# A two-layer decoder trunk: clearing moved, a pad of 64 bytes, an earlier transpose, and another way back for the last expert's rows

## The chip, the cores and the metric

The kernel runs on one core of one Trainium2 chip. The metric is the device time of one execution in microseconds. A core has five engines, each with its own instruction queue: TensorE (PE, with its weight loads as PEld), VectorE (DVE), ScalarE (ACT), GpSimd (POOL) and SyncE (SP). They wait for each other by semaphores. DMAs are issued from the queues of SP and POOL and carried out by 16 DMA engines that both share.

## What is computed

A batch of one sequence of 256 tokens, 1024 wide, goes through two layers, all in float32. After each half of a layer comes a LayerNorm of `alpha * x + f(x)`.

```python
for l in range(DEPTH):                       # DEPTH = 2
    if l % 2 == 0:
        h = even_mixer(x, ...)               # attention (8 heads) and Mamba-2 mixer (16 heads)
    else:
        h = odd_mixer(x, ...)                # dilated attention, 16 heads
    x = layer_norm(ALPHA * x + h, ln_mix_g[l], ln_mix_b[l])
    if l % 2 == 0:
        f = swiglu(x, ffn_w_in[e], ffn_w_down[e])          # 1024 -> 2 x 2816 -> 1024
    else:
        f = moe_swiglu(x, moe_router[e], moe_w_in[e], moe_w_down[e])
    x = layer_norm(ALPHA * x + f, ln_ffn_g[l], ln_ffn_b[l])
```

`moe_swiglu` gives each token to its 2 best of 8 experts (1024 -> 2 x 3584 -> 1024 each) and adds the two results, weighted by the softmax of the two router values.

## The kernel before

**Three products for one.** TensorE multiplies in `float32r`. To keep float32's accuracy each operand is cut into a high part (ScalarE rounds it, L567 for weights) and a low part (VectorE subtracts, L854), and `mm3` (L1370 through `mm`) makes three matmuls: high with high, high with low, low with high. The weights come in units of 128 x 2048 numbers, 1 MB each: SP loads a unit into one of six buffers `raw` (L391), ScalarE and VectorE cut it, TensorE uses it in 12 matmuls of 512 columns (24 where both token tiles use it, 48 of 256 columns in some phases). `lo_done` counts units cut, `w_used` units used. Cut units lie in three slots of `w_hi` and `w_lo`; in the experts six slots turn, three of them in `w_hi`/`w_lo`, three in `spare`.

**Memory.** Tiles are laid out one behind another. `arena` is a plain stretch of 17200 words per partition that is carved up by hand; `spare` starts at the same address as `arena` and covers its first 12288 words, which are free while experts run. Behind it lie, at word 12288, `gb` (gain and bias of the next LayerNorm) and `x_slot`/`y_slot` at 15360. The sum of the widths of all tiles puts `w_hi`, `w_lo` and `t_hi` at multiples of 128 bytes, and `arena` and `spare` at 159296 bytes, a multiple of 64 but not of 128.

**The order** is written out by hand, one program for each engine. GpSimd's program issues the parameter loads, among them `gb` anew for each of four LayerNorms (L527, L528, then L532, L533 in a loop over three), and clears `rows_by_slot`, a table in HBM of 17 x 128 rows of 4 KB, by one DMA out of a zeroed piece of the arena (L524). It waits there for nothing that comes late: the clear is issued just ahead of the parameters of LayerNorm 0 (L527, L528). `layer_norm(n, ...)` is VectorE's: per tile of 128 tokens and half of the columns an addition and L931, then L933, L935, after a wait for `gb` L939, L942, and L946 for both halves. VectorE cuts one weight unit between the two tiles of LayerNorm 0. TensorE transposes each tile when it is normalized (`turn_x`, L1396).

**The experts.** The rows of x are scattered by GpSimd (L541) to slots sorted by expert, 128 slots per run; 8 runs here. Each run takes 42 weight units: the hidden width 3584 is done in four steps of 1024, 1024, 1024 and 512 (`STEPS`). For step n, `up(0, n)` and `up(2, n)` make gate and value in PSUM, ScalarE's `silu(n)` and VectorE's `gate(n)` (L1304) combine them, TensorE's `turn(n)` transposes the result (L1815), ScalarE's and VectorE's `turned(n)` (L800, L1310) cut it into `gT_hi` and `gT_lo`, and `down(n)` multiplies it by the down weights. There is one pair `gT_hi`/`gT_lo` for all steps. ScalarE and VectorE run their cuts at most four units ahead (`cuts_until`); `cuts(k)` means: cut up to unit k + 4. `gathered()` prepares the next run's x. SP stores the run's output to `rows_by_slot` (L459) and loads the next x (L465). TensorE's order in a run is

```python
up(0, 3)
turn(2)
turn_slots()
up(2, 3)
down(2)
turn(3)
down(3)
```

**The end.** After the last run ScalarE copies its output to `y_slot` (L788), SP stores it (L475), GpSimd gathers for each token tile the rows of both experts into `y_tok` (L546, four gathers), VectorE adds them, weighted by `l1`, in `last_add` (L1349, L1352) inside LayerNorm 3, and SP writes the result (L488). The scaling of x by ALPHA (L1329) stands in the last run.

## Time and profile before

| | us |
|---|---|
| median of 3 runs | 1602.49 (1601.88 to 1602.73) |
| the profiled execution | 1603.83 |
| its span, first to last instruction | 1602.0 |
| TensorE busy | 1490.3 |
| VectorE busy | 1170.5 |
| ScalarE busy | 972.3 |
| GpSimd busy | 31.9 |

The prediction is made against the profiled execution and carried over to the median. In rows of the timeline the first number is the start from the span's beginning, the second the length, and what stands in brackets is the time that the engine was idle before, with what ended it.

### The profile page before, as it was taken

The page shows a single profiled execution, that of the slowest core. Times are in us where ns is not written, and L with a number is a line of the kernel's source. Part 1 is how long each engine was busy: PE and PEld are TensorE (multiplying, and loading weights), DVE is VectorE, ACT ScalarE, POOL GpSimd, SP SyncE. Part 2 cuts the span into 40 slices and gives each one's busy share as a digit, 9 for nine tenths or more (in the row PEclk, how much of TensorE's full clock was granted, in tenths as well). Part 3 has the DMA queues.
Part 4 walks back from the last instruction along what each step waited for, and adds up shares of the span by engine and source line. Part 5 has one row for each costly group of instructions (what it writes and reads, how often), then busy time and mean ns, then how long its engine had stood idle before and what let it go on. Part 6 is the DMA issues. An engine that isn't in the chain of part 4 may idle for free.

```text
span 1602.0 us, 20722 instructions
## 1 busy us (share of the span) xinstructions
PE 1490.3 (93%) x7793; PEld 1267.6 (79%) x7793; DVE 1170.5 (73%) x893; ACT 972.3 (61%) x791; POOL 31.9 (2%) x39
## 2 busy tenths in 40 slices
PE   7999929999899879999999999999999999999992
PEld 6898729999798768878878878878887887887881
DVE  4589635454654569887887887888898898898893
ACT  3565514343345528767767767767767777777670
POOL 2000100000000010000000000000000000000000
PEclk9999969999999979999999999999999999999997
DMA  9542476556354239999999999999999999999962
GB/s 329 180 152 83 151 305 197 171 189 204 133 199 137 85 132 367 392 374 348 393 371 347 393 362 357 388 363 351 404 367 343 401 365 344 400 365 357 389 261 92
DMA packets 153032, 462.12 MB, mean 288 GB/s; under 512 B 7423, under 2 KB 30015, under 8 KB 152992
## 3 DMA queue, kind: packets, MB, share of 16 engines
q1 hardware_dynamic: 147200, 440.24, 74.0%
q0 software_dynamic: 5792, 21.34, 3.9%
q8 instruction: 26, 0.43, 0.1%
q14 instruction: 14, 0.11, 0.0%
HBM read 444.71 MB, written 16.84 MB: 288 GB/s over the span
## 4 chain that ended last, share of the span: by engine, by line
issue 62%; PE 26%; DVE 6%; DMA 3%; ACT 2%; POOL 1%; SPq 0%; POOLq 0%; DVEq 0%; ACTq 0%
PE ps L1370 25%; DMA arena<-in_ln_mix_b_dram 2%; DMA raw<-in_even_w_in_dram 1%; DVE w_lo L854 1%; DVE stat L931 1%; DVE xn L939 1%; DVE xn L946 1%; ACT w_hi L567 0%; DVE xn L959 0%; PE ps L1460 0%; DMA arena<-rows_by_slot,rows 0%; ACT arena L602 0%; DVE t_lo L860 0%; ACT arena L623 0%; POOL rows_by_slot L541 0%
## 5 line engine op out<-in xcount | busy, mean ns | idle before, releaser
L854 DVE TENSOR_TENSOR w_lo<-raw,w_hi 128x2048 fp32r<-128x2048 f32 x240 | 539.9, 2287 | 82.3 <-ACT w_hi L567 82.3
L567 ACT ACTIVATE w_hi<-raw 128x2048 fp32r<-128x2048 f32 x240 | 450.7, 1914 | 128.5 <-PE ps L1370 126.0
L854 DVE TENSOR_TENSOR spare<-raw,spare 128x2048 fp32r<-128x2048 f32 x168 | 378.4, 2288 | 91.2 <-ACT spare L567 91.2
L1370 PE MATMUL ps<-spare,t_hi 128*128 128x512 f32 x1344 | 423.4, 396 | 11.9 <-DVE t_lo L1310 11.9
L1370 PE MATMUL ps<-w_hi,t_hi 128*128 128x512 f32 x872 | 345.7, 396 | 8.1 <-DVE t_lo L860 3.7
L567 ACT ACTIVATE spare<-raw 128x2048 fp32r<-128x2048 f32 x168 | 318.2, 1914 | 43.2 <-PE ps L1370 36.4
L1370 PE MATMUL ps<-w_hi,t_lo 128*128 128x512 f32 x872 | 341.9, 392 | 0.0
L1370 PE MATMUL ps<-w_lo,t_hi 128*128 128x512 f32 x872 | 341.9, 392 | 0.0
L1370 PEld LDWEIGHTS ps<-spare,t_hi 128*128 128x128 f32 x1344 | 250.6, 187 | 73.4 <-DVE w_lo L854 12.1
L1370 PE MATMUL ps<-spare,t_lo 128*128 128x512 f32 x672 | 265.1, 394 | 0.0
L1370 PE MATMUL ps<-t_hi,w_hi 128*128 128x256 f32 x672 | 194.4, 289 | 6.3 <-DVE w_lo L1069 3.1
L1370 PEld LDWEIGHTS ps<-w_hi,t_hi 128*128 128x128 f32 x872 | 164.8, 189 | 43.0 <-issue 6.0
L1370 PEld LDWEIGHTS ps<-w_hi,t_lo 128*128 128x128 f32 x872 | 164.7, 189 | 35.3
L1370 PE MATMUL ps<-t_lo,w_hi 128*128 128x256 f32 x672 | 192.6, 287 | 0.0
L1370 PE MATMUL ps<-t_hi,w_lo 128*128 128x256 f32 x672 | 192.4, 286 | 0.0
L1370 PEld LDWEIGHTS ps<-w_lo,t_hi 128*128 128x128 f32 x872 | 165.0, 189 | 33.5
L1370 PEld LDWEIGHTS ps<-spare,t_lo 128*128 128x128 f32 x672 | 125.9, 187 | 30.8
L1370 PEld LDWEIGHTS ps<-t_hi,w_hi 128*128 128x128 f32 x672 | 131.4, 196 | 8.3 <-DVE w_lo L1069 3.5
L1370 PEld LDWEIGHTS ps<-t_lo,w_hi 128*128 128x128 f32 x672 | 131.6, 196 | 0.4
L1370 PEld LDWEIGHTS ps<-t_hi,w_lo 128*128 128x128 f32 x672 | 131.4, 195 | 0.0
L800 ACT ACTIVATE t_hi<-ps 128x1024 fp32r<-128x1024 f32 (+1 forms) x32 | 29.4, 919 | 135.2 <-PE ps L1815 135.2
L1310 DVE TENSOR_TENSOR t_lo<-ps,t_hi 128x1024 fp32r<-128x1024 f32 (+1 forms) x32 | 34.9, 1091 | 59.9 <-ACT t_hi L800 59.4
(206 smaller groups left out, 855.9 us busy)
## 6 DMA issues: line engine op xcount, KB each, us to landing
raw<-in_moe_w_in_dram SPq DMA_DIRECT2D x224, 1024.0 KB, 7.3
raw<-in_moe_w_down_dram SPq DMA_DIRECT2D x112, 1024.0 KB, 8.0
raw<-in_ffn_w_in_dram SPq DMA_DIRECT2D x22, 1024.0 KB, 5.3
...
rows_by_slot<-arena POOLq DMA_DIRECT2D x1, 8704.0 KB, 35.4
...
```

What stands on the lines that cost most here:

```text
L567: act.activation(cut_hi[cut_slot(n)], raw[:, n % RAW, :], ACT.Copy).then_inc(hi_done, 1)
L800: act.activation(gT_hi[:, 0:STEPS[n]].rearrange("p (b s) -> p b s", b=banks), ps[:, 6:6 + banks, :], ACT.Copy).then_inc(aT_h, 1)
L854: dve.tensor_tensor(cut_lo[slot], raw[:, n % RAW, :], cut_hi[slot].bitcast(F32), ALU.subtract).then_inc(lo_done, 1)
L931: mine(dve.bn_stats(stat[:, t, half, :], xn[:, t, 512 * half:512 * half + 512]))
L939: mine(dve.scalar_tensor_tensor(out=xn[:, t, :], in0=xn[:, t, :], scalar=mv[:, t, 0:1], in1=gb[:, 0, :], op0=ALU.subtract, op1=ALU.mult))
L946: dve.scalar_tensor_tensor(out=xn[:, t, cols], in0=xn[:, t, cols], scalar=rstd[:, t, 2:3], in1=gb[:, 1, cols], op0=ALU.mult, op1=ALU.add). ...
L1310: dve.tensor_tensor(gT_lo[:, 0:STEPS[n]].rearrange("p (b s) -> p b s", b=banks), ps[:, 6:6 + banks, :], gT_hi[:, 0:STEPS[n]].rearrange("p ...
L1370: return pe.matmul(o, a, b, start=start, stop=True, skip_group_check=True)
```

## The change

It has four parts.

1. A tile `pad` of 64 bytes per partition ahead of `arena` and `spare`, which move from 159296 to 159360.
2. The clear of `rows_by_slot` is issued after LayerNorm 0 and the loads of the next parameters.
3. `turn(3)` stands after the first two of `down(2)`'s four units. The last step gets its own place for `gT_hi`/`gT_lo`; `cuts(40)` becomes `cuts(38)`, so that ScalarE and VectorE come to `turned(3)` two units earlier.
4. The last run's output no longer goes through HBM. During the last run GpSimd gathers the rows that the runs before have left (a token of the last run finds zeros there), one tile of 128 tokens at a time, and VectorE adds them in `weighted(t)`. `y_tok` is smaller and lies over `gb`, so the parameters of LayerNorm 3 are loaded after the second `weighted`. VectorE builds `Pm` for the last run, a matrix of zeros and ones of tokens by slots, and `rank[:, 3]`, the weights. When the output is in PSUM it is cut in two halves `y_hi` and `y_lo`, `Pm` is transposed, and TensorE puts the rows to their tokens by 8 matmuls of 512 columns. `last_add` is then one operation per half.

```diff
+        sb("pad", [P, 16])
...
-        y_tok = area(0, 2 * TT * D).rearrange("p (k t c) -> p k t c", k=2, t=TT)
+        y_tok = area(12288, 2 * D).rearrange("p (k c) -> p k c", k=2)
...
-        gT_hi = t_hi[:, D:2 * D]
+        gT_hi = [t_hi[:, D:2 * D]] * 3 + [t_hi[:, 2 * D:2 * D + 512]]
...
-            with sp.If(sp.value_load(runs[0:1, 0:1], min_val=NE, max_val=RUNS) > NE):
-                last_outputs(RUNS)
-            with sp.Else():
-                last_outputs(NE)
...
-            pool.wait_ge(set_up, 5)
-            pool.dma_start(slots.rearrange("(r p) c -> p r c", p=P), ...).then_inc(cleared, 16)
             pool.wait_ge(tr_hi, TR_BEFORE[3])
             pool.dma_start(gb[:, 0, :], everywhere(ln_mix_g[0], D)).then_inc(par_in, 16)
...
+                if n == 0:
+                    pool.wait_ge(set_up, 5)
+                    pool.dma_start(slots.rearrange("(r p) c -> p r c", p=P), ...).then_inc(cleared, 16)
...
-            pool.wait_ge(y_last, 16)
+            pool.wait_ge(y_ready, 1)
             for t in range(TT):
+                if t:
+                    pool.wait_ge(y_added, t)
                 for k in range(2):
...
+            pool.wait_ge(y_added, TT)
+            pool.dma_start(gb[:, 0, :], everywhere(ln_ffn_g[1], D)).then_inc(par_in, 16)
+            pool.dma_start(gb[:, 1, :], everywhere(ln_ffn_b[1], D)).then_inc(par_in, 16)
...
-            outputs(0)
+            act.wait_ge(w_used, unit.at(0))
+            for half in range(2):
+                act.activation(y_hi[:, 512 * half:512 * half + 512], ps[:, 4 + half, :], ACT.Copy).then_inc(yh, 1)
...
+            def weighted(t):
+                dve.wait_ge(y_back[t], 32)
+                settle()
+                mine(dve.scalar_tensor_tensor(out=xn[:, t, :], in0=y_tok[:, 0, :], scalar=l1[:, 7, t:t + 1], in1=xn[:, t, :], ...))
+                settle()
+                dve.scalar_tensor_tensor(out=xn[:, t, :], in0=y_tok[:, 1, :], scalar=l1[:, 6, t:t + 1], in1=xn[:, t, :], ...).then_inc(y_added, 1)
...
                 gate(2, cuts(28))
+                if last:
+                    weighted(0)
                 cuts(34)
                 turned(2)
+                if last:
+                    weighted(1)
                 gate(3, cuts(36))
                 gathered()
-                cuts(40)
+                cuts(38)
                 turned(3)
...
+            dve.wait_ge(pmT_ps, 1)
+            dve.tensor_copy(PmT, ps[:, 6, 0:SEQ]).then_inc(pmT_sb, 1)
+            for half in range(2):
+                dve.wait_ge(yh, half + 1)
+                dve.tensor_tensor(y_lo[:, cols], ps[:, 4 + half, :], y_hi[:, cols].bitcast(F32), ALU.subtract).then_inc(yl, 1)
...
-                down(2)
+                down(2, (0, 1))
                 turn(3)
+                down(2, (2, 3))
                 down(3)
+
+            pe.wait_ge(pm_sb, 2 * TT)
+            for t in range(TT):
+                ins = pe.transpose(ps[:, 6, t * P:t * P + P], Pm[:, t, :], ident)
+            ins.then_inc(pmT_ps, 1)
+            pe.wait_ge(pmT_sb, 1)
+            for t in range(TT):
+                for half in range(2):
+                    if t == 0:
+                        pe.wait_ge(yl, half + 1)
+                    mm(ps[:, 2 * t + half, :], PmT[:, t * P:t * P + P], y_hi[:, cols], start=True)
+                    mm(ps[:, 2 * t + half, :], PmT[:, t * P:t * P + P], y_lo[:, cols]).then_inc(sc_ps, 1)
```

GpSimd's order around LayerNorm 0, before (`rows_by_slot<-arena` is the clear; `in_ln_mix_b` the parameter that VectorE waits for):

```order
L521 DMA arena<-bias_by_distance 128x16x256
L522 MEMSET arena 128x4096
L524 DMA rows_by_slot<-arena 128x17x1024
L527 DMA arena<-in_ln_mix_g_dram 128x1024
L528 DMA arena<-in_ln_mix_b_dram 128x1024
L529 DMA rout<-in_moe_router_dram 128x8x8
L532 DMA arena<-in_ln_ffn_g_dram 128x1024
```

and now:

```order
L522 DMA arena<-bias_by_distance 128x16x256
L523 MEMSET arena 128x4096
L525 DMA arena<-in_ln_mix_g_dram 128x1024
L526 DMA arena<-in_ln_mix_b_dram 128x1024
L527 DMA rout<-in_moe_router_dram 128x8x8
L530 DMA arena<-in_ln_ffn_g_dram 128x1024
L531 DMA arena<-in_ln_ffn_b_dram 128x1024
L534 DMA rows_by_slot<-arena 128x17x1024
```

The clear has moved from ahead of the first two parameter loads to behind the next two.

TensorE's order at the end of a run, before. A row REGISTER_ALU of `arrive` begins a weight unit; rows with `con,arena` and x4 are turn(3):

```order
L1366 REGISTER_ALU
L1370 MATMUL ps<-spare,t_hi 128x512 x2
L1370 MATMUL ps<-spare,t_lo 128x512
...
L1813 REGISTER_ALU
L1815 MATMUL ps<-con,arena 128x128 x4
L1366 REGISTER_ALU
L1370 MATMUL ps<-spare,t_hi 128x512 x2
...
L1370 MATMUL ps<-w_hi,t_hi 128x512
```

and now:

```order
L1403 REGISTER_ALU
L1407 MATMUL ps<-w_hi,t_hi 128x512
L1407 MATMUL ps<-w_lo,t_hi 128x512
...
L1850 REGISTER_ALU
L1852 MATMUL ps<-con,arena 128x128 x4
L1403 REGISTER_ALU
L1407 MATMUL ps<-spare,t_hi 128x512 x2
L1407 MATMUL ps<-spare,t_lo 128x512
...
L1407 MATMUL ps<-w_hi,t_hi 128x512
```

The transposes stood between the last unit of `down(2)` and the first of `down(3)`, both read from `spare`; now they follow `down(2)`'s second unit, read from `w_hi`/`w_lo`, and three units from `spare` come behind them.

VectorE's order in the last run, from `turned(1)` on, before:

```order
L1310 TENSOR_TENSOR t_lo<-ps,t_hi 128x1024
L1329 TENSOR_SCALAR xn<-xn 128x1024 x2
L852 REGISTER_ALU
L854 TENSOR_TENSOR spare<-raw,spare 128x2048
...
L1304 TENSOR_TENSOR arena<-arena,ps 128x1024
L852 REGISTER_ALU
L854 TENSOR_TENSOR spare<-raw,spare 128x2048
```

and now:

```order
L1319 TENSOR_TENSOR t_lo<-ps,t_hi 128x1024
...
L1349 TENSOR_SCALAR xn<-xn 128x1024
L1351 TENSOR_SCALAR l<-l 128x1
L1352 TENSOR_TENSOR rank<-lg,l 128x2
...
L1355 TENSOR_SCALAR rank<-rot,l 128x2
L1356 TENSOR_TENSOR rank<-rank 128x2
L1359 TENSOR_SCALAR arena<-con,rank 128x128 x2
...
L1313 TENSOR_TENSOR arena<-arena,ps 128x1024
L1330 SCALAR_TENSOR_TENSOR xn<-arena,l,xn 128x1024
L1333 SCALAR_TENSOR_TENSOR xn<-arena,l,xn 128x1024
```

Seven small operations follow the scaling, and two multiply-adds over 1024 columns follow gate(2); two more follow `turned(2)`.

## Rows read from the trace of the kernel before

**Rows 1.** The page: span, and busy time by engine.

```profile
span 1602.0 us, 20722 instructions
...
PE 1490.3 (93%) x7793; PEld 1267.6 (79%) x7793; DVE 1170.5 (73%) x893; ACT 972.3 (61%) x791; POOL 31.9 (2%) x39
```

**Rows 2.** Timeline, LayerNorm 0: start us, length, what; idle before and its releaser.

```profile
202.69 0.15 DVE L935 TENSOR_SCALAR rstd<-mv 128x1 f32<-128x1 f32 x1
...
208.73 0.39 PE L1370 MATMUL ps<-w_hi,t_lo 128*128 128x512 f32 x1
...
229.65 1.28 DVE L939 SCALAR_TENSOR_TENSOR xn<-xn,mv,arena 128x1024 f32<-128x1024 f32 x1 [26.81 <-DMA arena<-in_ln_mix_b_dram]
...
234.57 0.68 DVE L959 SCALAR_TENSOR_TENSOR xn<-xn,ps 128x512 f32<-128x512 f32 x1
...
239.03 1.41 DVE L946 SCALAR_TENSOR_TENSOR xn<-xn,rstd,arena 128x512 f32<-128x512 f32 x2
...
242.03 0.55 PE L1370 MATMUL ps<-t_hi,w_hi 128*128 128x256 f32 x1 [0.23 <-DVE t_lo L860]
```

**Rows 3.** DMA from 191 to 228 us (q1, weights: packets, MB), and two loads of GpSimd's queue.

```profile
DMA packets 5144, 14.27 MB, mean 386 GB/s; under 512 B 122, under 2 KB 2170, under 8 KB 5142
...
q1 hardware_dynamic: 2352, 3.15, 23.0%
...
rows_by_slot<-arena POOLq DMA_DIRECT2D x1, 8704.0 KB, 35.4
...
arena<-bias_by_distance POOLq DMA_DIRECT2D x1, 2048.0 KB, 10.9
```

**Rows 4.** A parameter load at 241 us; and the FFN, by windows.

```profile
arena<-in_ln_ffn_b_dram POOLq DMA_DIRECT2D x1, 512.0 KB, 6.0
...
242.00:440.00 198.00, 191.37 (x1336) 179.64 (x1336) 101.68 (x81) 78.89 (x64) 0.91 (x2) 0.98 0.55 181
```

**Rows 5.** One expert, by windows: PE, PEld, DVE, ACT, POOL, clock, DMA share, GB/s.

```profile
957.00:1079.00 122.00, 120.47 (x542) 98.32 (x540) 102.84 (x53) 89.08 (x57) 0.00 (x0) 1.00 0.98 370
```

**Rows 6.** Timeline of TensorE: where weight units change between `spare` and `w_hi`.

```profile
1525.24 0.63 PE L1370 MATMUL ps<-spare,t_hi 128*128 128x512 f32 x2
...
1533.64 0.39 PE L1370 MATMUL ps<-w_hi,t_hi 128*128 128x512 f32 x1
...
1541.82 0.63 PE L1370 MATMUL ps<-spare,t_hi 128*128 128x512 f32 x2
```

**Rows 7.** Waits over the span (us, times, longest); timeline around turn(3), last expert.

```profile
PE ps L1370 <- DVE t_lo L1310: 11.9, 8, 1.5
...
1565.75 0.60 PE L1815 MATMUL ps<-con,arena 128*128 128x128 f32 x4
...
1567.83 0.73 PE L1370 MATMUL ps<-spare,t_hi 128*128 128x512 f32 x2 [1.49 <-DVE t_lo L1310]
```

**Rows 8.** Timeline of the last expert: VectorE, and TensorE at the third unit of down(2).

```profile
1522.16 1.29 DVE L1329 TENSOR_SCALAR xn<-xn 128x1024 f32<-128x1024 f32 x2
...
1549.55 1.23 DVE L1310 TENSOR_TENSOR t_lo<-ps,t_hi 128x1024 fp32r<-128x1024 f32 x1 [2.58 <-ACT t_hi L800]
...
1556.26 0.68 DVE L1304 TENSOR_TENSOR arena<-arena,ps 128x512 f32<-128x512 f32 x1
...
1560.15 0.63 PE L1370 MATMUL ps<-spare,t_hi 128*128 128x512 f32 x2
```

**Rows 9.** Timeline of the tail.

```profile
1573.70 1.08 ACT L788 ACTIVATE arena<-ps 128x512 f32<-128x512 f32 x2 [6.72 <-PE ps L1370]
...
1577.72 0.98 POOL L546 DMA_INDIRECT arena<-rows_by_slot,rows  x1 [979.96 <-DMA rows_by_slot<-arena]
...
1583.92 0.75 DVE L1349 SCALAR_TENSOR_TENSOR xn<-arena,l,xn 128x512 f32<-128x512 f32 x1 [16.21 <-DMA arena<-rows_by_slot,rows]
...
1591.41 0.75 DVE L1349 SCALAR_TENSOR_TENSOR xn<-arena,l,xn 128x512 f32<-128x512 f32 x1
...
1597.57 1.42 DVE L946 SCALAR_TENSOR_TENSOR xn<-xn,rstd,arena 128x512 f32<-128x512 f32 x2
```

More of the change, by code:

```diff
@@ L230, in trunk @@
         mT_lo = t_lo[:, :].rearrange("p (c s) -> p c s", c=12)
-        gT_hi = t_hi[:, D:2 * D]
-        gT_lo = t_lo[:, D:2 * D]
+        gT_hi = [t_hi[:, D:2 * D]] * 3 + [t_hi[:, 2 * D:2 * D + 512]]
+        gT_lo = [t_lo[:, D:2 * D]] * 3 + [t_lo[:, 2 * D:2 * D + 512]]
+        y_hi, y_lo = t_hi[:, 0:D], t_lo[:, 0:D]
+        PmT = t_hi[:, 2 * D + 512:2 * D + 512 + SEQ]
         xg_hi = t_hi[:, 0:D].rearrange("p (c j) -> p c j", c=KC)
@@ L313, in trunk @@
         y_out = sem("y_out")
-        y_last = sem("y_last")
+        y_ready = sem("y_ready")
+        y_added = sem("y_added")
+        pmT_ps = sem("pmT_ps")
+        pmT_sb = sem("pmT_sb")
+        yh = sem("yh")
+        yl = sem("yl")
+        sc_ps = sem("sc_ps")
         y_back = [sem(f"y_back{t}") for t in range(TT)]
@@ L529, in _ @@
             pool.dma_start(rout[:, :, :], moe_router[0].rearrange("(k p) e -> p k e", p=P)).then_inc(con_in, 16)
-            for n, (g, b) in enumerate(((ln_ffn_g[0], ln_ffn_b[0]), (ln_mix_g[1], ln_mix_b[1]), (ln_ffn_g[1], ln_ffn_b[1]))):
+            for n, (g, b) in enumerate(((ln_ffn_g[0], ln_ffn_b[0]), (ln_mix_g[1], ln_mix_b[1]))):
                 pool.wait_ge(x_new, 2 * TT * (n + 1))
@@ L1315, in _ @@
             lo()
+            def weighted(t):
+                dve.wait_ge(y_back[t], 32)
+                settle()
+                mine(dve.scalar_tensor_tensor(out=xn[:, t, :], in0=y_tok[:, 0, :], scalar=l1[:, 7, t:t + 1], in1=xn[:, t, :],
+                                              op0=ALU.mult, op1=ALU.add))
+                settle()
+                dve.scalar_tensor_tensor(out=xn[:, t, :], in0=y_tok[:, 1, :], scalar=l1[:, 6, t:t + 1], in1=xn[:, t, :],
+                                         op0=ALU.mult, op1=ALU.add).then_inc(y_added, 1)
             def expert(last=False):
@@ L1342, in _ @@
             expert(last=True)
+            dve.wait_ge(pmT_ps, 1)
+            dve.tensor_copy(PmT, ps[:, 6, 0:SEQ]).then_inc(pmT_sb, 1)
+            for half in range(2):
+                cols = slice(512 * half, 512 * half + 512)
+                dve.wait_ge(yh, half + 1)
+                dve.tensor_tensor(y_lo[:, cols], ps[:, 4 + half, :], y_hi[:, cols].bitcast(F32), ALU.subtract).then_inc(yl, 1)
             def last_add(t, half):
                 cols = slice(512 * half, 512 * half + 512)
-                if half == 0:
-                    dve.wait_ge(y_back[t], 32)
-                mine(dve.scalar_tensor_tensor(out=xn[:, t, cols], in0=y_tok[:, 0, t, cols], scalar=l1[:, 7, t:t + 1], in1=xn[:, t, cols],
-                                              op0=ALU.mult, op1=ALU.add))
-                settle()
-                return dve.scalar_tensor_tensor(out=xn[:, t, cols], in0=y_tok[:, 1, t, cols], scalar=l1[:, 6, t:t + 1], in1=xn[:, t, cols],
+                dve.wait_ge(sc_ps, 2 * t + half + 1)
+                return dve.scalar_tensor_tensor(out=xn[:, t, cols], in0=ps[:, 2 * t + half, :], scalar=rank[:, 3, t:t + 1], in1=xn[:, t, cols],
                                                 op0=ALU.mult, op1=ALU.add)
@@ L1816, in turn, with down @@
                 ins.then_inc(aT_ps, 1)
-            def down(n):
-                pe.wait_ge(aT_l, t_c.up())
-                for u in range(STEPS[n] // 256):
+            def down(n, units=None):
+                if not units or units[0] == 0:
+                    pe.wait_ge(aT_l, t_c.up())
+                for u in units or range(STEPS[n] // 256):
                     slot = arrive()
@@ L1826, in down @@
                             cols = slice(512 * half, 512 * half + 512)
-                            ins = mm3(ps[:, 4 + half, :], gT_hi[:, rows], gT_lo[:, rows], w[0][:, k, cols], w[1][:, k, cols],
+                            ins = mm3(ps[:, 4 + half, :], gT_hi[n][:, rows], gT_lo[n][:, rows], w[0][:, k, cols], w[1][:, k, cols],
                                       start=(n == 0 and u == 0 and k == 0))
```

30 lines of the change are left out of this document (19 added, 11 removed).

## The prediction, as it was made before the run

> **What bounds the kernel now.** I read the page first. The span is 1602.0 us and TensorE is busy for 93% of it [rows 1], so a microsecond counts only where TensorE stands still, where its matmuls come slower than they could, or in the tail behind its last matmul. I therefore looked through the timeline for holes of TensorE, and found three kinds of loss that the diff touches.
>
> The first hole is LayerNorm 0. VectorE has its statistics at 202.69 + 0.15, then does nothing for 26.81 us and starts L939 at 229.65; the named releaser is the load of `ln_mix_b` [rows 2]. TensorE ends its projection at 208.73 + 0.39 = 209.1 and does not multiply again before 242.03 [rows 2]. That load stands on GpSimd's queue behind the clearing of `rows_by_slot`, 8704 KB that take 35.4 us [rows 3].
>
> The second is in the experts. All eight look alike: 122 us each, TensorE busy for 120.5 of them, no engine of the others over 103 [rows 5]. TensorE's only hole is once per expert, before `down(3)`: 8 waits, 11.9 us together, for VectorE's L1310 [rows 7].
>
> The third is the tail: ScalarE copies the output at 1573.70, as soon as the last matmul has ended, it goes out to HBM, GpSimd gathers from 1577.72, VectorE adds and normalizes from 1583.92 until 1597.57 + 1.42 = 1598.99, and the span ends 3.0 us later [rows 1, 9].
>
> **The clear moves behind LayerNorm 0.** The two parameter loads now follow the bias table directly. Loads of this kind land 6.0 us after their issue when the queue is free [rows 4]. Ahead of them stands the bias table's load, 2048 KB in 10.9 us [rows 3], issued some 5 us before they are; so they can't begin before about 197, and I expect them to land at 200 to 202, just before VectorE asks at 202.8. So the wait of 26.81 goes. What is late next: the addition of tile 1 stood at 234.57 and would stand near 207.9; its second half starts 1.3 us later, at 209.2, when TensorE's last product (209.1) is just there. So the chain fits almost without a new wait. The end of LayerNorm 0 moves by 26.6 to 26.8 us. TensorE's restart, 3.00 us from VectorE's last L946 at 239.03 to the first matmul at 242.03 [rows 2], comes after a pause of 4 us instead of 23 and 6 and may be a little shorter. I take **27.0**, with 25 (the loads are 2 us late) and 28 (a full us from the restart) as bounds.
>
> The clear itself is now issued when LayerNorm 0 is done, near 214, and lies beside the dense FFN. There the weight loads need 181 GB/s [rows 4]. In the stretch of the clear the weight queue moved 3.15 MB in 37 us, 85 GB/s [rows 3]: the FFN would be short of 96 GB/s for some 30 us, 2.9 MB or under three units of 1 MB. When the FFN starts, all six raw buffers are full, and the FFN eats one in 6 us. So three units of the six cover it and I cost it at **0**; without that cover it costs up to three units of 6 us less what is caught up, and I take 6 us for that case.
>
> **The pad.** By the widths of the tiles in the code, `w_hi` and `w_lo` start at a multiple of 128 bytes per partition, `arena` and `spare` start 64 bytes off one; with 64 bytes more `spare` stands as `w_hi` does, modulo 256 too. In the experts half the weight units are read out of `spare`. The page gives the same mean time for both kinds, so the difference has to be read from starts: 36 matmuls on `spare` take from 1525.24 to 1533.64, 8.40 us, and the next 36 on `w_hi`/`w_lo` take until 1541.82, 8.18 us [rows 6]. The page's `spare` groups hold 1344 + 672 = 2016 matmuls, 56 blocks of 36: 56 x 0.22 = **12.3**. The lower bound is 0: that the address is the cause is inferred, the trace has no third placement. I take the full amount because the two places differ in nothing else that I find. No row bounds a loss, apart from the rival below.
>
> **turn(3) inside down(2).** Before, TensorE transposes the last quarter, waits for ScalarE's and VectorE's halves of it and only then begins `down(3)`: four transposes at 1565.75, the next matmul at 1567.83 [rows 7]. The idle time is 1.49; since without a wait a matmul starts some 0.16 before the modelled end of the one ahead (0.39 long, one each 0.23), the wait costs 1.65. Now two units of `down(2)`, 24 matmuls or 5.5 us, follow the transposes, and ScalarE (0.6) and VectorE (0.7) work under them. 8 x 1.65 = **13.2**, with 11.9 as the other bound [rows 7]. The price: turn(3) needs VectorE's gate(3) 5.5 us earlier. In the last expert gate(3) ended at 1556.94 and turn(3) now stands at 1560.15 [rows 8], 3.2 us later. ScalarE, which had cut units 0 and 1 of the next expert before its copy, now first waits for turn(3): those cuts come 2 us later, and TensorE needs them only after `down(3)`, 11 us behind turn(3). Nothing is late in experts 1 to 7.
>
> **The last expert.** VectorE gets new work between its cuts: about 1.2 us of small operations and four multiply-adds over 1024 columns, 1.28 each as L939 [rows 2]; 6.3 in all, 3.8 before unit 32 and 2.5 after it. It sat idle for 2.58 before L1310 at 1549.55 [rows 8]. So gate(3) comes 3.7 later against a margin of 3.2: a stall of **0.5** (bounds 0 and 3). The multiply-adds also wait for gathered rows. VectorE releases GpSimd when both scalings are done, 1522.16 + 1.29 = 1523.5, and needs the rows after the small operations, four cuts and gate(2), some 11 us later. In the tail two gathers are there 6.2 us after the first issue (1577.72 to 1583.92) [rows 9], with idle queues; beside the weight loads I double the 2.5 us that 1 MB takes. That makes 9 us, 2 in hand. The last norm's parameters are issued near 1553 and needed after 1577: hidden.
>
> The Trainium skill, "SBUF — State Buffer", section "Who interferes with whom", speaks against this place: VectorE instructions with two SBUF inputs, such as the cuts, contend with a GpSimd instruction that reads SBUF, and the second to come is blocked until the first is done. No row of this trace has gathers beside back-to-back cuts. What that would do is rival C; without the rule the term stays as above.
>
> **The tail.** From the end T of the last matmul, 1573.7: ScalarE makes the two high halves in 1.08 [rows 9]; VectorE's low halves run behind them, done near T + 2.0; the first pair of selection matmuls ends at T + 2.1. The transposes of Pm and the copy of PmT end earlier. First addition at T + 2.2. Before, a tile took 1591.41 - 1583.92 = 7.5 us and 7.6 to the end; each loses two of four multiply-adds, 0.78 with the gap, and the rest reads PSUM as L959 does, 0.68 for 0.75 [rows 2, 9]: 5.85 each. VectorE ends at T + 2.2 + 11.7 = 1587.6 where it ended at 1599.0: **11.4**. Bounds 9 (semaphores and a cold TensorE cost 2.4 more) and 12.5.
>
> **Sum.** 27.0 + 12.3 + 13.2 + 11.4 - 0.5 = 63.4. The profiled execution took 1603.83 with a span of 1602.0; it would take 1540.4. The median of the runs is 1602.49, so 1539.1: I say 1539.
>
> **Rivals.**
>
> A. The pad changes nothing: matmuls on `spare` stay at 0.233. For it: only inference links address and pace. Against: the difference is there in each pair of blocks. 1539 + 12.3 = 1551.
>
> B. The experts become bound by DMA. For it: the DMA engines were busy for 0.98 of an expert at 370 GB/s [rows 5], and without its losses an expert of 122 would be 118.7 us long and ask for 380. If 370 is the ceiling, 25.5 us don't come: 1564; a part of it gives 1555. Against: in the clear's stretch the same engines moved 386 [rows 3], and TensorE never waited for weights.
>
> C. The gathers of the last expert are late. GpSimd would be held for the rest of a cut (up to 2.3 us) at each of two gathers, 4.6 in all against 2 in hand, and a second pair could add the same again: 3 to 6 us, 1542 to 1545.
>
> D. The clear starves the FFN: 6 us, 1545.
>
> E. Slower than before: the new order closes a circle in each expert. gate(3), turn(3), ScalarE's copy, its cuts for the next expert, VectorE's, and TensorE behind them follow one another, where ScalarE had been two cuts ahead. If these cuts came later than TensorE wants them by more than 63.4 / 8 = 7.9 us, the gain would be eaten. With 10 us it is 8 x 10 - 63.4 = 17 over the old time: 1619. Against: the cuts have 9 us of room after their delay of 2.
>
> **Chances.** Forecast (1536 to 1542) 0.64; A 0.12; B 0.06; C 0.12; D 0.03; E 0.02; the change otherwise inert, within 0.2%, 0.01. The range must take in A and C and the bounds of the sum: 1534 to 1552. Leaving out B and E leaves some 1 in 10 outside. A difference of 0.2% (3 us) is about what a measurement of this kernel can tell from none: faster 0.97, same 0.01, slower 0.02.
>
> **What would show it.** L939 of LayerNorm 0 starts within 2 us of its statistics, and the first FFN matmul stands near 215. The clear's transfer lies in the FFN and TensorE has no hole there. A block of 36 matmuls on `spare` takes 8.18. The wait before `down(3)` is gone from the list of waits and no other of eight has come; an expert takes 118.7. From the last matmul to the end of the span it is 17 us instead of 28. Wrong would be: a row of TensorE waiting for cuts, ScalarE waiting often for loads of expert weights, or VectorE waiting for the gathered rows for more than 1 us.

## The result, and the profile after

The changed kernel takes **1536.49 us** (median of 4 runs, 1534.89 to 1539.5), the one before 1602.22 beside it (1601.88 to 1602.73). The ratio is 0.9592, with a 95% interval of 0.9575 to 0.9608. The prediction was 1539, with a range of 1534 to 1552. The execution whose profile is shown took 1539.5 with a span of 1537.7, so it lies 3.0 over its median, where the profiled execution of before lay 1.3 over the median of its runs (1602.49). Line numbers have moved: matmuls stand at L1407 now, cuts at L574 and L863, `turned` at L807 and L1319, `weighted` at L1330 and L1333, `last_add` at L1389.

The page, beside [rows 1]: TensorE is busy 13 us less and its share goes from 93% to 96%.

```profile
span 1537.7 us, 20755 instructions
...
PE 1477.0 (96%) x7803; PEld 1270.1 (83%) x7803; DVE 1173.6 (76%) x903; ACT 972.5 (63%) x791; POOL 36.2 (2%) x39
```

**LayerNorm 0** in the timeline, beside [rows 2]:

```profile
202.79 0.15 DVE L944 TENSOR_SCALAR rstd<-mv 128x1 f32<-128x1 f32 x1
202.86 1.28 DVE L948 SCALAR_TENSOR_TENSOR xn<-xn,mv,arena 128x1024 f32<-128x1024 f32 x1
...
208.04 0.68 DVE L968 SCALAR_TENSOR_TENSOR xn<-xn,ps 128x512 f32<-128x512 f32 x1
...
212.50 1.41 DVE L955 SCALAR_TENSOR_TENSOR xn<-xn,rstd,arena 128x512 f32<-128x512 f32 x2
```

```profile
213.31 1.97 PE L1433 MATMUL ps<-con,xn 128*128 128x128 f32 x8 [3.21 <-DVE xn L955]
215.50 0.55 PE L1407 MATMUL ps<-t_hi,w_hi 128*128 128x256 f32 x1 [0.23 <-DVE t_lo L869]
```

L948 (L939 before) follows its statistics without a wait, and the first matmul of the FFN has gone from 242.03 to 215.50, by 26.5 us. By windows, the columns as in [rows 5] (PE, PEld, DVE, ACT, POOL, clock, DMA share, GB/s), first LayerNorm 0's last 7 us, then the transposes and the first 4.2 us of the FFN, then one expert:

```profile
206.00:213.00 7.00, 4.10 (x23) 3.27 (x21) 6.83 (x10) 2.12 (x2) 0.00 (x0) 0.99 0.63 210
213.00:219.70 6.70, 6.17 (x28) 5.80 (x29) 5.92 (x10) 5.14 (x6) 2.34 (x3) 0.50 0.60 179
959.00:1077.30 118.30, 118.30 (x542) 98.36 (x541) 102.52 (x53) 89.08 (x56) 0.00 (x0) 1.00 0.99 383
```

And the same stretch of the kernel before:

```profile
235.00:242.00 7.00, 1.97 (x8) 1.57 (x8) 6.08 (x12) 1.64 (x4) 1.06 (x2) 0.50 0.48 150
242.00:244.20 2.20, 2.17 (x10) 2.20 (x11) 2.17 (x6) 2.20 (x3) 0.00 (x0) 0.50 0.98 339
```

The clock is at half (0.50, that is 1.2 GHz) in both, but before it fell while TensorE still stood idle in LayerNorm 0, and only 2.2 us of matmuls ran at half speed. Now it falls after a stretch in which TensorE worked 4.10 of 7 us, and 6.7 us of work run at half speed. From its first matmul to the transposes behind it the FFN takes 191.2 us, 0.8 more than the 190.4 of before.

That length belongs to this execution and not to the kernel. The second profile of the changed kernel (e0_again below) has half the stretch behind the same restart, its FFN takes 190.5, and the stretch at half clock near 510, of which the sum below speaks, isn't there either (506 to 516 us ran at 1.00). By windows, e0_again:

```profile
213.00:216.40 3.40, 2.91 (x15) 2.56 (x14) 3.30 (x7) 3.38 (x6) 2.21 (x3) 0.50 0.66 199
216.40:219.70 3.30, 3.30 (x29) 3.30 (x29) 3.30 (x2) 1.19 (x1) 0.00 (x0) 1.00 1.00 336
```

**The clear** lies in the FFN. Issues from 200 to 260 us, with the median time to landing:

```profile
rows_by_slot<-arena POOLq DMA_DIRECT2D x1, 8704.0 KB, 34.0
raw<-in_ffn_w_in_dram SPq DMA_DIRECT2D x5, 1024.0 KB, 11.7
```

The loads beside it are slow (some 5 us elsewhere in the FFN), but the list of waits has no row of TensorE or ScalarE that waits for one of them in this stretch.

**The experts.** SP stores the output of a run once per run. Its issues between 715 and 975 us (count, shortest, median and longest ns, first and last start), in the kernel before and in the changed one:

```profile
L459 SPq DMA_DIRECT2D rows_by_slot<-arena x2: 368/370/373, 751.3 to 873.2; - x2
```

```profile
L468 SPq DMA_DIRECT2D rows_by_slot<-arena x3: 367/368/372, 722.7 to 959.3; - x3
```

The pitch, from one store to the next, is 873.2 - 751.3 = 121.9 before (121.84 unrounded) and (959.3 - 722.7) / 2 = 118.3 now (118.31), 3.5 us less in each of eight runs: 28. TensorE is busy for 118.30 of 118.30 in the window above. The wait of [rows 7] (11.9, 8 times) is gone from the list of waits. ScalarE, though, waits for expert weights more often than it did: 29 times for 22.1 us in all, of which the largest entry is shown, where the list of the kernel before has 6 times for 4.8.

```profile
ACT spare L574 <- DMA raw<-in_moe_w_in_dram: 14.9, 18, 2.1
```

Mean length of a matmul on either place from 600 to 1500 us, before and after:

```profile
L1370 PE MATMUL ps<-spare,t_lo 128*128 128x512 f32 x624 | 246.1, 394 | 0.0
...
L1370 PE MATMUL ps<-w_hi,t_lo 128*128 128x512 f32 x619 | 241.4, 390 | 0.0
```

```profile
L1407 PE MATMUL ps<-spare,t_lo 128*128 128x512 f32 x641 | 249.5, 389 | 0.0
...
L1407 PE MATMUL ps<-w_hi,t_lo 128*128 128x512 f32 x636 | 247.7, 390 | 0.0
```

**The last expert.** GpSimd's gathers and VectorE beside them:

```profile
1473.00 0.97 POOL L550 DMA_INDIRECT arena<-rows_by_slot,rows  x1 [900.41 <-DVE xn L1349]
1474.28 2.53 POOL L550 DMA_INDIRECT arena<-rows_by_slot,rows  x1 [0.30 <-issue]
1486.50 2.75 POOL L550 DMA_INDIRECT arena<-rows_by_slot,rows  x1 [9.69 <-DVE xn L1333]
1489.56 1.90 POOL L550 DMA_INDIRECT arena<-rows_by_slot,rows  x1 [0.30 <-issue]
```

```profile
1473.69 2.28 DVE L863 TENSOR_TENSOR spare<-raw,spare 128x2048 fp32r<-128x2048 f32 x1
1475.90 6.69 DVE L863 TENSOR_TENSOR w_lo<-raw,w_hi 128x2048 fp32r<-128x2048 f32 x3
...
1483.63 1.28 DVE L1330 SCALAR_TENSOR_TENSOR xn<-arena,l,xn 128x1024 f32<-128x1024 f32 x1
```

The view of L550 from 1470 to 1480 us gives the time from issue to landing of the first two:

```profile
DMA to landing us min/median/max: 7.1/7.9/8.6
```

So the second pair of rows was there at 1474.3 + 8.6 = 1482.9, and VectorE read it at 1483.63: 0.7 us in hand, where I had counted on 2. TensorE has no hole in this run.

The rows also show how long an issue is held. The cut that ran when the second issue began ended at 1473.69 + 2.28 = 1475.97, and the issue ended at 1476.81, 0.84 later. All 35 issues that begin beside a cut, in the two profiles of the changed kernel and those of ten variants below, end 0.81 to 0.84 us behind the end of that cut, whether they began 0.35 or 1.21 us into it.

**The tail.** Beside [rows 9], which began at 1573.70 and ended at 1602.0:

```profile
1520.07 0.39 PE L1407 MATMUL ps<-w_hi,t_lo 128*128 128x512 f32 x1
...
1520.49 1.08 ACT L838 ACTIVATE t_hi<-ps 128x512 fp32r<-128x512 f32 x2 [10.32 <-PE ps L1407]
...
1521.12 1.29 DVE L1383 TENSOR_TENSOR t_lo<-ps,t_hi 128x512 fp32r<-128x512 f32 x2
...
1521.96 0.47 PE L1407 MATMUL ps<-t_hi 128*128 128x512 f32 x1 [1.29 <-DVE t_lo L1383]
...
1522.70 0.75 DVE L1389 SCALAR_TENSOR_TENSOR xn<-ps,rank,xn 128x512 f32<-128x512 f32 x1 [0.29 <-PE ps L1407]
...
1528.63 0.74 DVE L1389 SCALAR_TENSOR_TENSOR xn<-ps,rank,xn 128x512 f32<-128x512 f32 x1
...
1533.21 1.42 DVE L955 SCALAR_TENSOR_TENSOR xn<-xn,rstd,arena 128x512 f32<-128x512 f32 x2
```

From the start of ScalarE's copies to the end of the span it is 1537.7 - 1520.5 = 17.2 us, where it was 28.3: 11.1 gained.

For these two executions the sum of the spans closes: 26.5 (LayerNorm 0) - 0.8 (the FFN's start) - 0.5 (one more stretch of 3.4 us at half clock in the second layer's attention, near 510) + 28.0 (experts) + 11.1 (tail) = 64.3 = 1602.0 - 1537.7.

### The profile page after: what moved, and what is told of

It is laid out like the page before. It is cut to its first block, busy times and chain, and to the rows that moved or that the text cites. A ratio compares the mean times of both kernels' runs of the same rounds, so it can differ in the third digit from the quotient of the medians.

```text
span 1537.7 us, 20755 instructions
## 1 busy us (share of the span) xinstructions
PE 1477.0 (96%) x7803; PEld 1270.1 (83%) x7803; DVE 1173.6 (76%) x903; ACT 972.5 (63%) x791; POOL 36.2 (2%) x39
## 4 chain that ended last, share of the span: by engine, by line
PE 90%; DVE 6%; ACT 2%; issue 1%; DMA 1%; SPq 0%; DVEq 0%; ACTq 0%
PE ps L1407 87%; PE ps L1852 2%; DVE w_lo L863 1%; DMA raw<-in_even_w_in_dram 1%; DVE stat L940 1%; ACT w_hi L574 1%; DVE xn L948 1%; DVE xn L955 0%; PE ps L1832 0%; DVE t_lo L869 0%; DVE xn L968 0%; PE ps L1497 0%; ACT arena L609 0%; PE ps L1433 0%; ACT arena L630 0%
## 5 line engine op out<-in xcount | busy, mean ns | idle before, releaser
L863 DVE TENSOR_TENSOR w_lo<-raw,w_hi 128x2048 fp32r<-128x2048 f32 x240 | 540.4, 2285 | 82.6 <-ACT w_hi L574 82.5
L574 ACT ACTIVATE w_hi<-raw 128x2048 fp32r<-128x2048 f32 x240 | 451.7, 1915 | 126.3 <-PE ps L1407 116.7
L863 DVE TENSOR_TENSOR spare<-raw,spare 128x2048 fp32r<-128x2048 f32 x168 | 377.8, 2286 | 72.0 <-ACT spare L574 72.0
L1407 PE MATMUL ps<-spare,t_hi 128*128 128x512 f32 x1344 | 415.3, 390 | 0.0
L1407 PE MATMUL ps<-w_hi,t_hi 128*128 128x512 f32 x872 | 345.4, 396 | 7.9 <-DVE t_lo L869 3.5
L574 ACT ACTIVATE spare<-raw 128x2048 fp32r<-128x2048 f32 x168 | 318.1, 1917 | 40.4 <-PE ps L1407 25.5
L1407 PE MATMUL ps<-w_hi,t_lo 128*128 128x512 f32 x872 | 341.9, 392 | 0.0
L1407 PE MATMUL ps<-w_lo,t_hi 128*128 128x512 f32 x872 | 341.4, 392 | 0.0
L1407 PEld LDWEIGHTS ps<-spare,t_hi 128*128 128x128 f32 x1344 | 251.1, 188 | 51.3
L1407 PE MATMUL ps<-spare,t_lo 128*128 128x512 f32 x672 | 261.6, 389 | 0.0
L1407 PE MATMUL ps<-t_hi,w_hi 128*128 128x256 f32 x672 | 194.5, 289 | 6.2 <-DVE w_lo L1078 3.1
L1407 PEld LDWEIGHTS ps<-w_hi,t_hi 128*128 128x128 f32 x872 | 165.2, 189 | 42.2 <-issue 6.0
L1407 PEld LDWEIGHTS ps<-w_hi,t_lo 128*128 128x128 f32 x872 | 164.8, 189 | 35.1
L1407 PE MATMUL ps<-t_lo,w_hi 128*128 128x256 f32 x672 | 192.7, 287 | 0.0
L1407 PE MATMUL ps<-t_hi,w_lo 128*128 128x256 f32 x672 | 192.5, 287 | 0.0
L1407 PEld LDWEIGHTS ps<-w_lo,t_hi 128*128 128x128 f32 x872 | 165.2, 189 | 33.0
L1407 PEld LDWEIGHTS ps<-spare,t_lo 128*128 128x128 f32 x672 | 126.2, 188 | 26.3
L1407 PEld LDWEIGHTS ps<-t_hi,w_hi 128*128 128x128 f32 x672 | 131.7, 196 | 8.2 <-DVE w_lo L1078 3.5
L1407 PEld LDWEIGHTS ps<-t_lo,w_hi 128*128 128x128 f32 x672 | 131.8, 196 | 0.4
L1407 PEld LDWEIGHTS ps<-t_hi,w_lo 128*128 128x128 f32 x672 | 131.6, 196 | 0.0
L807 ACT ACTIVATE t_hi<-ps 128x1024 fp32r<-128x1024 f32 (+1 forms) x32 | 29.4, 920 | 110.0 <-PE ps L1852 110.0
L1319 DVE TENSOR_TENSOR t_lo<-ps,t_hi 128x1024 fp32r<-128x1024 f32 (+1 forms) x32 | 34.8, 1089 | 46.0 <-ACT t_hi L807 46.0
## 6 DMA issues: line engine op xcount, KB each, us to landing
raw<-in_even_w_in_dram SPq DMA_DIRECT2D x17, 1024.0 KB, 11.1
```

What stands on the lines that cost most here:

```text
L574: act.activation(cut_hi[cut_slot(n)], raw[:, n % RAW, :], ACT.Copy).then_inc(hi_done, 1)
L807: act.activation(gT_hi[n][:, 0:STEPS[n]].rearrange("p (b s) -> p b s", b=banks), ps[:, 6:6 + banks, :], ACT.Copy).then_inc(aT_h, 1)
L863: dve.tensor_tensor(cut_lo[slot], raw[:, n % RAW, :], cut_hi[slot].bitcast(F32), ALU.subtract).then_inc(lo_done, 1)
L1319: dve.tensor_tensor(gT_lo[n][:, 0:STEPS[n]].rearrange("p (b s) -> p b s", b=banks), ps[:, 6:6 + banks, :], gT_hi[n][:, 0:STEPS[n]].rearran ...
L1407: return pe.matmul(o, a, b, start=start, stop=True, skip_group_check=True)
```

## The experiments

The first four undo or isolate one part each. Times are medians of 4 runs; the kernel before, on the same chips, was at 1602.4 to 1603.0.

**e1_no_pad**: the changed kernel without the pad.

```diff
-        sb("pad", [P, 16])
```

> The changed kernel without the pad of 64 bytes. Theory (the address of `spare` sets the pace of matmuls that read from it): 36 matmuls on `spare` take 8.40 us again instead of 8.16, an expert lasts 120.0 instead of 118.3, and the time is 13 us over the changed kernel's, near 1549.5. Rival (the gain in the experts came from the earlier transposes alone and the pad only happened to be there): blocks stay at 8.16 and the time within 2 us of 1536.5.

Measured: 1552.76 (1551.78 to 1553.93), ratio 0.9689 [0.9673, 0.9705], 16.3 above the changed kernel.

```profile
L467 SPq DMA_DIRECT2D rows_by_slot<-arena x3: 367/367/373, 723.0 to 963.2; - x3
```

```profile
L1406 PE MATMUL ps<-spare,t_lo 128*128 128x512 f32 x628 | 247.6, 394 | 0.0
```

The pitch of the experts is (963.2 - 723.0) / 2 = 120.1, 1.8 more, and the length on `spare` is back at 394 ns. Rival A (the pad does nothing) is out. The pad is worth 8 x 1.8 = 14 us by the pitch, and 16 by the medians; both are more than the 12.3 of the prediction. The interval of the ratio alone is 2.6 us to either side, so 14 and 16 can't be told apart.

**e2_turn_back**: `turn(3)` behind all of `down(2)` again.

```diff
-                down(2, (0, 1))
-                turn(3)
-                down(2, (2, 3))
+                down(2)
+                turn(3)
...
-                cuts(38)
+                cuts(40)
```

> The changed kernel with turn(3) behind the whole of down(2) again, cuts(40) in place of cuts(38), and the separate place for the last step kept. Theory: the wait of 1.5 us before down(3) is back eight times, 13 us more, near 1549.7. Rival (the wait is covered anyway once the matmuls run faster, or a wait for DMA takes its place): under 5 us more.

Measured: 1552.43 (1549.73 to 1554.62), ratio 0.968 [0.9662, 0.9697], 15.9 above. The wait is back in the list, eight times, as in [rows 7], and the pitch is (965.4 - 725.2) / 2 = 120.1:

```profile
PE ps L1407 <- DVE t_lo L1319: 12.4, 8, 1.6
```

```profile
L468 SPq DMA_DIRECT2D rows_by_slot<-arena x3: 367/368/373, 725.2 to 965.4; - x3
```

8 x 1.8 = 14.6 us by the pitch (120.13 against 118.31), more than the idle time of 12.4 that the list shows. From the start of the last transpose to the next matmul it is 1.83 us in seven of the eight runs and 1.76 in the last (1.76 in the kernel before), where it is 0.03 in the changed kernel: 1.80 a hole. The rival is out.

**e3_clear_back**: the clear ahead of LayerNorm 0's parameters again.

```diff
+            pool.wait_ge(set_up, 5)
+            pool.dma_start(slots.rearrange("(r p) c -> p r c", p=P), ...).then_inc(cleared, 16)
             pool.wait_ge(tr_hi, TR_BEFORE[3])
...
-                if n == 0:
-                    pool.wait_ge(set_up, 5)
-                    pool.dma_start(slots.rearrange("(r p) c -> p r c", p=P), ...).then_inc(cleared, 16)
```

> The changed kernel with the clear issued ahead of the parameters of LayerNorm 0 again. Theory: VectorE waits 26.8 us for ln_mix_b; the first matmul of the FFN moves from 215.5 to 242, the FFN itself gets 0.8 us shorter: 26 us more, near 1562. Rival (the clear costs the FFN several us where it is now): under 23 us more.

Measured: 1563.62 (1562.68 to 1564.16), ratio 0.9756 [0.974, 0.9772], 27.1 above. The wait is back:

```profile
227.94 1.28 DVE L947 SCALAR_TENSOR_TENSOR xn<-xn,mv,arena 128x1024 f32<-128x1024 f32 x1 [27.14 <-DMA arena<-in_ln_mix_b_dram]
```

The theory's 26 stands and the rival is out: the clear costs the FFN nothing that shows here.

**e4_tail_back**: the kernel before with the pad, the moved clear and the earlier `turn(3)`, but with its own way back of the last expert's rows.

> The kernel before with the pad, the moved clear and the earlier turn(3): the tail is the old one, and the last expert has no added work. Theory: from the last matmul to the end of the span 28.3 us instead of 17.2, and nothing else differs: 11 us over the changed kernel, near 1547.6. Rival (the added work in the last expert costs TensorE some us, so that the new tail nets less): 6 to 9 us more.

Measured: 1547.38 (1547.11 to 1547.96), ratio 0.9653 [0.9637, 0.9669], 10.9 above. This is the tail less whatever the new work costs in the last expert; the spans give 11.1 for the tail alone, so the new work costs nothing that shows, and the rival's 6 to 9 is out.

**e0_again**: the changed kernel, once more, beside the next three.

> The changed kernel itself, timed once more beside the three pads below, so that differences of a few us between kernels can be set against what two calls of one kernel differ by. Every theory expects 1536.5 within 2 us, experts at a pitch of 118.3 us.

Measured: 1536.33 (1535.84 to 1536.81), ratio 0.9585 [0.9569, 0.9601]. Two medians of one kernel differ by 0.2; the four executions of the first spread over 4.6 us, and the second's profile is the one whose clock is shown above.

**Which address is quick?** In the prediction I named two properties of the pad: `spare` then starts at a multiple of 128 bytes, and stands as `w_hi` does, modulo 256 too. The first one I took for the rule, and tried it with other pads (edit: `sb("pad", [P, 32])`, `[P, 48]`, `[P, 8]`).

> The pad is 128 bytes a partition instead of 64, so the arena and the spare slots start where they did without any pad, taken modulo 128, though not at the same address. Theory (what counts is the start of the slots modulo 128 bytes): the slow blocks are back, the blocks of 36 matmuls on spare at 8.40 us instead of 8.16 and the expert period about 119.8, the whole near 1550 to 1553, as without the pad. Rival (any shift of the addresses is as good as another, it was one unlucky address): 1536.5, blocks 8.16.

> The pad is 192 bytes a partition: the slots start at the same place modulo 128 as in the changed kernel, at another modulo 256. Theory (modulo 128 counts): 1536.5 within 2 us and blocks of 8.16 us. Rival (it is modulo 256 or a single address that counts): blocks of 8.40 and about 1550.

> The pad is 32 bytes a partition: the slots start at 96 modulo 128, in place of 64 without a pad and 0 with the pad of 64 bytes. If only a start at a multiple of 128 is quick, the blocks of 36 matmuls take 8.40 us and the whole is near 1551. If only a start at 64 modulo 128 is slow, they take 8.16 and the whole is 1536.5. Nothing so far tells between these; starts at 96 modulo 128 stand in no block of the kernels seen. The chance is about even, with blocks between the two, near 8.28, as a third outcome.

Measured: 1544.15 (1542.97 to 1544.66), ratio 0.9635 [0.9618, 0.9651]; 1551.77 (1548.93 to 1552.87), 0.9685 [0.9669, 0.9701]; 1550.18 (1549.48 to 1550.95), 0.9674 [0.9658, 0.969]. The theory falls: 192 bytes put `spare` at a multiple of 128, and it is slow; 128 bytes put it where it was without a pad, modulo 128, and it is half quick. Two more kernels ask for the period and for what the address is to be compared with.

```diff
-        sb("pad", [P, 16])
+        sb("pad", [P, 80])
```

> The pad is 320 bytes a partition. The runs with pads of 0, 32, 64, 128 and 192 bytes gave means of 233.3, 233.3, 227.1, 229.4 and 233.0 ns between matmuls on spare; in the built programs spare then starts at 159296, 159328, 159360, 159424 and 159488 bytes, and w_hi and w_lo (227) at 65664 and 90240. The quick ones of these are all 128 modulo 256, and also 128 modulo 512; modulo 128 does not sort them. With 320 bytes spare starts at 159616, which is 128 modulo 256 and 384 modulo 512. Theory (the period is 256 bytes): 227 ns, blocks of 8.16 us and 1536.5. Rival (a period of 512 or more): 229 to 233 ns and 1544 to 1552.

Measured: 1536.14 (1534.94 to 1537.23), ratio 0.9589 [0.9573, 0.9605]: quick.

```diff
+        sb("pad", [P, 16])
         raw = sb("raw", [P, RAW, UNIT])
...
-        sb("pad", [P, 16])
```

> The pad of 64 bytes stands ahead of all other tiles: spare starts at 159360 as in the changed kernel, but raw, w_hi, w_lo, t_hi and t_lo are 64 bytes later, at 192 modulo 256 instead of 128. Theory 1 (the address of the moving operand by itself decides): matmuls on spare stay at 227 ns, those on w_hi and w_lo go to the 229.4 of the pad of 128 bytes (also 192 modulo 256), the whole to 1541 to 1544. Theory 2 (what decides is how the moving operand stands to the stationary one in t_hi and t_lo, or to raw): spare now stands to them as without a pad, 233 ns, w_hi and w_lo as ever, 227 ns, the whole near 1550.

Measured: 1549.9 (1548.37 to 1553.3), ratio 0.9669 [0.9653, 0.9685]: slow, although `spare` has the very address of the changed kernel. The stores of the runs with pads of 128, 192 and 320 bytes and with the pad in front, one fence each, give the pitch of their experts:

```profile
L468 SPq DMA_DIRECT2D rows_by_slot<-arena x3: 367/368/373, 720.5 to 959.0; - x3
```

```profile
L468 SPq DMA_DIRECT2D rows_by_slot<-arena x3: 368/368/373, 721.0 to 960.8; - x3
```

```profile
L468 SPq DMA_DIRECT2D rows_by_slot<-arena x3: 368/368/502, 717.8 to 954.5; - x3
```

```profile
L468 SPq DMA_DIRECT2D rows_by_slot<-arena x3: 367/367/372, 724.2 to 964.4; - x3
```

Put together, with the addresses of the built programs. The offset is the start of `spare` less that of `t_hi`, modulo 256; since `raw`, `w_hi`, `w_lo`, `t_hi` and `t_lo` all start alike modulo 256, it is the offset against each of them. The distances are means of start to next start of the matmuls on `spare` and on `w_hi`/`w_lo` between 600 and 1515 us, counted where they are 200 to 260 ns.

| pad, bytes | start of `spare` | offset | on `spare`, ns | on `w`, ns | pitch, us | median, us |
|---|---|---|---|---|---|---|
| 64 (changed kernel, again) | 159360 | 0 | 227.1 | 226.9 | 118.35 | 1536.3 |
| 320 | 159616 | 0 | 227.1 | 226.9 | 118.35 | 1536.1 |
| 128 | 159424 | 64 | 229.4 | 228.1 | 119.23 | 1544.2 |
| 192 | 159488 | 128 | 233.0 | 227.3 | 119.91 | 1551.8 |
| 0 | 159296 | 192 | 233.3 | 227.6 | 120.09 | 1552.8 |
| 64, in front of all | 159360 | 192 | 233.3 | 227.6 | 120.09 | 1549.9 |
| 32 | 159328 | 224 | 233.3 | 227.5 | 120.08 | 1550.2 |

Only an offset of 0 is quick, at two addresses that differ by 256, and the two rows with an offset of 192 are the same to the nanosecond at two addresses. What counts is how `spare` stands to the other tiles, modulo 256, not where it stands. Against which of them, the stationary operand's `t_hi`/`t_lo` that TensorE reads at the same time, or those of ScalarE and VectorE, stays open: no kernel here moves them apart.

**e8b_clear_twice**: is the FFN's cover large, or just enough?

```diff
                     pool.dma_start(slots.rearrange("(r p) c -> p r c", p=P), ...).then_inc(cleared, 16)
+                    pool.wait_ge(cleared, 16)
+                    pool.dma_start(slots.rearrange("(r p) c -> p r c", p=P), ...).then_inc(cleared, 16)
...
-            pool.wait_ge(cleared, 16)
+            pool.wait_ge(cleared, 32)
```

> The clear is done twice, one behind the other, so that it lies beside about 68 us of the feed-forward stage instead of 34. In the changed kernel a load waits 26.5 us in its slot before ScalarE cuts it when the clear starts, and 8.0 us at the least beside the clear (4 loads landed in the 31 us from 218 to 249, 7.8 us each, where one is used each 5.7 us). Theory (the single clear is hidden by that lead alone, and two are too many): another 34 us take 34 / 5.7 x 2.1 = 12.5 us from a lead of 8 to 10, so a stall of TensorE of 2 to 5 us near 270 to 285, the whole 1538 to 1542. Rival (once the ring is short, loads and clear share so that the loads keep up): the lead stays near 8 us, no stall, 1536.5.

Measured: 1536.12 (1534.19 to 1539.51), ratio 0.9593 [0.9577, 0.9609], no change. Issues from 205 to 300 us, and the waits for FFN weights, of which the changed kernel has none:

```profile
rows_by_slot<-arena POOLq DMA_DIRECT2D x2, 8704.0 KB, 34.2
raw<-in_ffn_w_in_dram SPq DMA_DIRECT2D x11, 1024.0 KB, 17.3
```

```profile
ACT w_hi L577 <- DMA raw<-in_ffn_w_down_dram: 3.2, 1, 3.2
...
ACT w_hi L577 <- DMA raw<-in_ffn_w_in_dram: 1.4, 1, 1.4
```

TensorE from 213 to 300 us, by windows:

```profile
213.00:300.00 87.00, 86.15 (x629) 82.11 (x628) 43.14 (x29) 35.15 (x28) 1.42 (x2) 1.00 1.05 394
```

The lead of the loads did run out as the theory has it: from 8.0 us beside the first clear to 0.1 for two loads near 274 and 279, and ScalarE waited for them. But TensorE was busy for 86.15 of 87 us and lost nothing. The order allows the cuts to be up to four units ahead of it, a second stock that I had left out, and the likely reason. The theory's price of 2 to 5 us is wrong, and so is the rival's picture of a lead that stays near 8. The single clear is hidden with room for another of its size; with the loads' lead at 0.1, hardly for more.

**e9_early_weighted**: VectorE stands idle while the first two gathers are issued.

```diff
+                    weighted(0)
                 gate(2, cuts(28))
-                if last:
-                    weighted(0)
```

> In the last expert VectorE waits for the first two gathers (weighted(0)) ahead of the cuts that stood before it (gate(2) with cuts up to 28), so that it is idle while GpSimd issues the second of them. In the changed kernel the first issue took 0.97 us, the next three 2.53, 2.75 and 1.90 beside VectorE's subtractions of two SBUF tiles. Theory (GpSimd's building of descriptors waits for VectorE's cuts): the second issue takes 0.97 now and lands within 6 us, while the third and fourth, beside cuts as before, stay at 1.9 to 2.8. Rival (the second of two gathers in a row is slow whatever VectorE does): 2.5 still. VectorE gives up about 5 us there and has some in hand, so TensorE stalls 0 to 5 us and the whole is 1536.5 to 1541.5.

Measured: 1545.05 (1542.38 to 1547.63), ratio 0.9647 [0.9631, 0.9663], 8.6 above. The gathers, VectorE's wait and TensorE's (lines are one less here for TensorE):

```profile
1468.47 0.98 POOL L550 DMA_INDIRECT arena<-rows_by_slot,rows  x1 [900.42 <-DVE xn L1349]
1469.76 0.96 POOL L550 DMA_INDIRECT arena<-rows_by_slot,rows  x1 [0.30 <-issue]
1479.23 2.75 POOL L550 DMA_INDIRECT arena<-rows_by_slot,rows  x1 [8.51 <-DVE xn L1333]
1482.29 1.90 POOL L550 DMA_INDIRECT arena<-rows_by_slot,rows  x1 [0.30 <-issue]
```

```profile
DVE xn L1330 <- DMA arena<-rows_by_slot,rows: 7.1, 1, 7.1
...
PE ps L1406 <- DVE spare L863: 5.6, 1, 5.6
```

The second issue takes 0.96 instead of 2.53, the other two are what they were: the stretching is VectorE's cuts, and nothing in the gathers themselves. The rival is out. That it is their two SBUF inputs, and not any long instruction of VectorE, no kernel here tries. The rest of the expectation missed: VectorE waited 7.1 us, not 5, TensorE stood for 5.6, and from 1481 to 1484, behind the hole, the clock was at 0.50:

```profile
1481.00:1484.00 3.00, 2.78 (x7) 2.20 (x8) 3.00 (x3) 0.00 (x0) 2.70 (x2) 0.50 0.48 108
```

Either gather takes 6.6 us to land here even with VectorE idle (0.5 us less than the first did beside cuts), so waiting for it at once costs far more than the stretching. The place under the cuts, where the change has it, is the right one.

No kernel that was run is quicker than the changed one; with 320 bytes of pad or a second clear it is the same.

## Why the prediction was right, and where it was not

The time was inside the range and 2.5 us off the forecast. By its own steps:

- **The clear, 27.0.** L948 starts as soon as its statistics are there and the restart has moved by 26.5, so the step on the load and the chain of LayerNorm 0 held. Behind it the profiled execution gave back 0.8 in the longer stretch at half clock and 0.5 in one more such stretch later, 25.2 in all. Neither belongs to the change: in e0_again, from the first matmul of the FFN to that of the experts, it takes 356.8 us, as in the kernel before (356.6), against 358.2 in the profiled execution. Undoing the move gives 27.1. Why executions of one kernel differ in these stretches stays open.
- **Its cost in the FFN, 0.** Right (190.5 us of FFN in e0_again against 190.4), and the reason (units in hand against a shortage of bandwidth) held; e8b suggests that I counted one stock of two.
- **The pad, 12.3, with that as its upper bound.** Right in direction, mis-sized: 8 x 1.8 = 14. The term rested on two blocks read from one pair of rows, 0.22 each. The distances in the table give 2016 matmuls on `spare` x 6.2 ns = 12.5 us; the rest comes from the matmuls on `w_hi` and `w_lo`, which are 0.7 ns slower while `spare` stands badly. I had taken them for undisturbed and used them as the measure. The rule in the first half of my sentence (a multiple of 128 bytes) is wrong; the half I added in passing (as `w_hi` stands, modulo 256) is the one that the runs bear out. A pad of 64 bytes meets both, so with the rule I believed in the forecast was right by luck.
- **turn(3), 13.2, between 11.9 and 13.2.** Mis-sized too: 14.6 by e2. A hole costs 1.73 (in the kernel before) to 1.80 us (in e2) from start to start; my allowance for the overlap of neighbouring matmuls came to 1.65. In both terms of the experts the upper bound was no bound, since it was the value itself.
- **The last expert, -0.5.** No stall. Gate(3) ended at 1507.41 + 0.68 = 1508.09, 0.85 us ahead of turn(3) at 1508.94: it came 2.4 us later against the margin of 3.2, not 3.7. Besides the 2.58 us that I set against the new work, VectorE had stood idle for 0.29 and 1.06 us in the same stretch of the kernel before, and the work filled those too. By e4 it costs nothing: 10.9 against the tail's 11.1. The four gathers of before took 0.98 or less each, with VectorE idle [rows 9]. The rule of the Trainium skill, "SBUF — State Buffer", section "Who interferes with whom" (a VectorE instruction with two SBUF inputs holds back a GpSimd instruction that reads SBUF), agrees with the trace, 2.53 and 2.75 us beside cuts and 0.96 without, each held until the running cut is done. The same section infers that a `tensor_tensor`, which these cuts are, does not hold up descriptor generation, since that needs the write interface alone; if the issue of a gather is such work, the trace differs, and the measurement decides. Rival C rested on it and was closer than I had it: the rows came with 0.7 us in hand. It was priced at a hold for both of the first two gathers, and only the second was held, since the first was issued ahead of the first cut.
- **The tail, 11.4.** 11.1.
- **The sum** of 63.4 stands against 64.3 in the spans. The errors of the terms partly cancel: +2.5 in the experts (28.0 against 12.3 + 13.2), -1.8 behind the clear, +0.5 in the last expert, -0.3 in the tail make the 0.9 found. The other 1.7 us between forecast and median come from the profiled executions, which lay 1.3 and 3.0 over their medians.

Rivals B and E: the experts moved 383 GB/s at a DMA share of 0.99, more than the 370 that B took for a ceiling, and TensorE never waited; no new wait closes E's circle. But one of my signs of being wrong did appear: ScalarE waits for expert weights 29 times (17 in e0_again) instead of 6. TensorE lost nothing by it, so the sign was badly chosen, but B is nearer than it was. Undone one at a time, the four parts give 16.3 + 15.9 + 27.1 + 10.9 = 70.2, and together they brought 65.7. The pitches explain 14 and 14.6 of the first two. The remaining 4.5 us are no more than the intervals of the four ratios allow, some 2.6 us to either side each, so no interplay of the parts is shown.
